# Expert outputs summed by an accumulating scatter into residual rows in HBM, and a sixth place for expert weights

### What does this kernel compute?

```python
weights = (g_oh[:, :, None] * ew[:, None, :]).astype(x.dtype)      # two non-zero experts per row
y = jnp.zeros_like(x)
for g in range(N_GROUPS):
    hg = jax.nn.silu(jnp.einsum('nd,edf->nef', x, wg[g])) * jnp.einsum('nd,edf->nef', x, wu[g])
    y = y + jnp.einsum('nef,efd->nd', hg * weights[:, g, :, None], wd[g])
...
x = x + ga2 * _hier_moe(h, w_rg, b_rg, w_re, b_re, w_eg, w_eu, w_ed)
...
y_prompt = _rms_norm(xp, g_final) * (1.0 + scp) + shp
y_sample = _rms_norm(xs, g_final) * (1.0 + scs) + shs
```

### What was edited?

`y_dram` with two places per row becomes `sum_dram` with one. While the second norm is taken, ScalarE's queue stores each prompt tile of `x_r` into it, and the 8 sample rows are zeroed from a block of zeros. Each expert's scatter then adds to these rows (`compute_op=ALU.add`), with the same row numbers as the gather, so that the second table of row numbers is gone (two of its VectorE operations per choice, a third of the columns of the table product). As two scatters may touch one row, a scatter is issued only when the one before it has landed. At the end a tile is one load of 512 KB of finished residual rows; the additions in VectorE are gone. As `x_r` is free after its store, gate and up of a sixth expert go there (`R_x`), and its down matrix in two halves elsewhere; a place is loaded again for the expert six further on.

```diff
-        y_dram = nc.dram_tensor("expert_rows_scratch", [4 * (T + B), D // 2], F32, kind="Internal").ap()
+        sum_dram = nc.dram_tensor("sum_rows_scratch", [2 * (T + B), D // 2], F32, kind="Internal").ap()
...
-            + [(view(R_sc, 0, [2048]), view(R_kv, 6144, [2048]), view(R_kv, 8192, [2048]))]
+            + [(view(R_sc, 0, [2048]), view(R_kv, 6144, [2048]), view(R_kv, 8192, [2048])),
+               (view(R_x, 0, [2048]), view(R_x, 2048, [2048]), None)]
+        split_down = [view(R_p, 0, [D]), view(R_t, 2048, [D])]
...
-        WSLOTS = 5
+        WSLOTS = 6
...
+                if t < NT:
+                    act.dma_start(sum_dram[t * 2 * P:(t + 1) * 2 * P, :].rearrange("(p a) d -> p (a d)", a=2),
+                                  x_r[:, t, :]).then_inc(S["vec_loaded"], 16)
...
             for t in range(NT):
-                act.wait_ge(S["x1_ready"], t + 6)
-                step(nc.scalar.activation(junk2[:, :], x_r[:, t, :], ACT.Square, accum_out=ssq[:, t:t + 1]))
+                act.wait_ge(yg_loaded[t], 32)
+                step(nc.scalar.activation(junk2[:, :], y_g[t][:, 0, :], ACT.Square, accum_out=ssq[:, t:t + 1]))
...
-                    step(V.tensor_scalar(one(9, a, b), tok2[:, a:b], 2.0, 2.0 * c - FAR, ALU.mult, ALU.add))
-                    for k, v in ((1, 9), (2, 7 + c)):
-                        V.tensor_tensor(vals[:, c, a:b, k * NE:(k + 1) * NE], oh[:, c, a:b, :], wide(v, a, b, NE), ALU.mult)
+                    V.tensor_tensor(vals[:, c, a:b, NE:2 * NE], oh[:, c, a:b, :], wide(7 + c, a, b, NE), ALU.mult)
...
-            def last_residual(t):
-                y = y_g[t][:, 0, :]
-                dve.wait_ge(yg_loaded[t], 32)
-                step(V.tensor_tensor(x_r[:, t, :], x_r[:, t, :], y, ALU.add))
-                V.tensor_tensor(x_r[:, t, :], x_r[:, t, :], y_g[t][:, 1, :], ALU.add).then_inc(S["x1_ready"], 1)
...
             def scatter(s, col):
-                return pool.indirect_dma_start(y_dram, bass.IndirectOffsetOnAxis(col, 0), y_e[s][:, :], None,
-                                               bounds_check=4 * (T + B) - 1, oob_is_err=False)
+                return pool.indirect_dma_start(sum_dram, bass.IndirectOffsetOnAxis(col, 0), y_e[s][:, :], None,
+                                               bounds_check=2 * (T + B) - 1, oob_is_err=False, compute_op=ALU.add)
...
                     pool.wait_ge(S["y_ready"], e - 4 + 3)
-                    scatter(e % 4, s_idx[:, e - 4:e - 3]).then_inc(y_stored[e % 4], 16)
+                    if e == 4:
+                        pool.wait_ge(S["vec_loaded"], 16 * (6 + NT + 2))
+                    else:
+                        pool.wait_ge(y_stored[(e - 1) % 4], 16 * ((e - 5) // 4 + 1))
+                    scatter(e % 4, g_idx[:, e - 4:e - 3]).then_inc(y_stored[e % 4], 16)
...
             gate_up(4, 4)
+            sp.wait_ge(S["h2_ready"], 5)
+            sp.wait_ge(S["vec_loaded"], 16 * (6 + NT + 2))
+            gate_up(5, 5)
             sp.wait_ge(S["mod_scaled"], 6)
             down(4, 4)
+            sp.wait_ge(S["mod_spread"], 14)
+            sp.wait_ge(S["tabs_done"], 1)
+            down(5, 5)
             for e in range(WSLOTS, NE):
-                sp.wait_ge(S["gu_done"], e - 4)
+                sp.wait_ge(S["gu_done"], e - WSLOTS + 1)
                 gate_up(e, e % WSLOTS)
-                sp.wait_ge(S["y_done"], e - 4)
+                sp.wait_ge(S["y_done"], e - WSLOTS + 1)
                 down(e, e % WSLOTS)
...
-                sp.dma_start(y_g[t][:, :, :].rearrange("p a d -> p (a d)"), tok_rows(t * P, P)).then_inc(yg_loaded[t], 16)
+                rows = sum_dram[2 * t * P:2 * (t + 1) * P, :].rearrange("(p a) d -> p (a d)", a=2)
+                sp.dma_start(y_g[t][:, 0, :], rows).then_inc(yg_loaded[t], 16)
```

More of the change, by code:

```diff
@@ L217, in build @@
         slot_is = view(R_t, 2048, [2, 5, P])
-        vals = view(R_sc, 2048, [2, 5, 3 * NE])
+        vals = view(R_sc, 2048, [2, 5, 2 * NE])
         oh = view(R_sc, 3008, [2, 5, NE])
@@ L241, in build @@
         mark = view(R_m, 96, [1])
-        s_idx = view(R_m, 64, [NE]).bitcast(I32)
         exp_w = [tuple(view(r, lo, [2048]) for lo in (0, 2048, 4096)) for r in (R_q, R_kv, R_w, R_cm)] \
-            + [(view(R_sc, 0, [2048]), view(R_kv, 6144, [2048]), view(R_kv, 8192, [2048]))]
+            + [(view(R_sc, 0, [2048]), view(R_kv, 6144, [2048]), view(R_kv, 8192, [2048])),
+               (view(R_x, 0, [2048]), view(R_x, 2048, [2048]), None)]
+        split_down = [view(R_p, 0, [D]), view(R_t, 2048, [D])]
         x_e = [view(R_t, i * 512, [512]) for i in range(4)]
@@ L310, in gate_wait @@
             s, n = e % WSLOTS, e // WSLOTS + 1
-            return (gate_loaded[s], 32 * n) if s < 4 else (unit_loaded[0], UNITS + 32 * n)
+            return ((gate_loaded[s], 32 * n) if s < 4 else (unit_loaded[0], UNITS + 32 * n) if s == 4
+                    else (a_loaded[0], 16 * 7 + 32 * n))
         def down_wait(e):
             s, n = e % WSLOTS, e // WSLOTS + 1
-            return (down_loaded[s], 16 * n) if s < 4 else (unit_loaded[1], UNITS + 16 * n)
+            return ((down_loaded[s], 16 * n) if s < 4 else (unit_loaded[1], UNITS + 16 * n) if s == 4
+                    else (a_loaded[1], 16 * 6 + 32 * n))
         ADA_AFTER = {0: (1, 3, 5, 7), 1: (1, 3, 5, 7), 2: (0, 1, 2, 3, 4, 5, 6, 7)}
@@ L903, in tables @@
                         m = P if t < NT else B
-                        last = nc.tensor.matmul(bank[2][:, 0:3 * NE], slot_is[0:m, c, t, :], vals[0:m, c, t, :],
+                        last = nc.tensor.matmul(bank[2][:, 0:2 * NE], slot_is[0:m, c, t, :], vals[0:m, c, t, :],
                                                 start=(c == 0 and t == 0), stop=(c == 1 and t == NT))
@@ L994, in down @@
             def down(s, xs):
-                dw = exp_w[s][2].rearrange("p (k n) -> p k n", k=2)
                 for k in range(2):
+                    dw = split_down[k] if s == 5 else exp_w[s][2][:, k * D:(k + 1) * D]
                     for half in range(2):
                         last = nc.tensor.matmul(bank[4 + xs][half * SLOTS:(half + 1) * SLOTS, :], hid_t[xs][:, k, :],
-                                                dw[:, k, half * 512:(half + 1) * 512], start=(k == 0), stop=(k == 1))
+                                                dw[:, half * 512:(half + 1) * 512], start=(k == 0), stop=(k == 1))
                 return last
@@ L1422, in _ @@
             act.wait_ge(S["y_all"], 1)
-            for b in range(B):
-                mine = y_dram[4 * (T + b):4 * (T + b + 1), :].rearrange("(a h) (s c) -> (h s) a c", a=2, c=P)
-                act.dma_start(y_s[B * b:B * (b + 1), :, :], mine).then_inc(yg_loaded[4], 16)
+            act.dma_start(y_s[:, 0, :], sum_dram[2 * T:2 * (T + B), :].rearrange("r (s c) -> (r s) c", c=P))\
+                .then_inc(yg_loaded[4], 16)
             for t in range(NT):
-                act.wait_ge(S["x1_ready"], t + 6)
-                step(nc.scalar.activation(junk2[:, :], x_r[:, t, :], ACT.Square, accum_out=ssq[:, t:t + 1]))
+                act.wait_ge(yg_loaded[t], 32)
+                step(nc.scalar.activation(junk2[:, :], y_g[t][:, 0, :], ACT.Square, accum_out=ssq[:, t:t + 1]))
                 nc.scalar.activation(ssq[:, t:t + 1], ssq[:, t:t + 1], ACT.Sqrt, bias=eps[:, 0:1], scale=1.0 / D)\
@@ L1891, in read_tables @@
                 V.tensor_scalar(g_idx[:, :], bank[2][:, 0:NE], far_half[:, 0:1], None, ALU.add)
-                V.tensor_scalar(s_idx[:, :], bank[2][:, NE:2 * NE], far_half[:, 0:1], None, ALU.add)
                 rows = bank[2][:, 0:NE]
-                V.tensor_copy(weights[:, :], bank[2][:, 2 * NE:3 * NE]).then_inc(S["half_ready"], 1)
+                V.tensor_copy(weights[:, :], bank[2][:, NE:2 * NE]).then_inc(S["half_ready"], 1)
                 dve.wait_ge(S["half_ready"], done + 1)
@@ L2043, in last_norm @@
                 y = y_g[t][:, 1, :]
-                step(V.scalar_tensor_tensor(y, x_r[:, t, :], rstd[:, t:t + 1], scf_p[:, :], ALU.mult, ALU.mult))
+                step(V.scalar_tensor_tensor(y, y_g[t][:, 0, :], rstd[:, t:t + 1], scf_p[:, :], ALU.mult, ALU.mult))
                 V.tensor_tensor(y, y, shf_p[:, :], ALU.add).then_inc(S["fin_ready"], 1)
@@ L2050, in sample_residual @@
                 dve.wait_ge(S["x_loaded"], 48)
-                dve.wait_ge(yg_loaded[4], 16 * B)
-                step(V.tensor_tensor(y_s[:, 0, :], y_s[:, 0, :], y_s[:, 1, :], ALU.add))
+                dve.wait_ge(yg_loaded[4], 16)
                 step(V.tensor_tensor(y_s[:, 0, :], y_s[:, 0, :], ga, ALU.mult))
@@ L2062, in sample_norm @@
                 V.tensor_tensor(y_s[:, 1, :], y_s[:, 1, :], rows_s[:, 2, :], ALU.add).then_inc(S["h_row_ready"], 1)
-            last_residual(0)
-            last_residual(1)
+            sample_residual()
             last_norm(0)
-            sample_residual()
-            last_residual(2)
             last_norm(1)
-            last_residual(3)
             last_norm(2)
```

(25 more changed lines are left out.)

### Where does the old version spend its time?

How to read it: one execution, slowest core, us unless ns; L and a number is a source line. 1 busy time by engine, 2 the same in 40 slices (tenths; PEclk the granted TensorE clock), 3 DMA queues, 4 the chain that set the end, 5 groups by cost and what they waited for, 6 DMA issues and landing times.

```text
span 898.3 us, 9756 instructions
## 1 busy us (share of the span) xinstructions
PE 764.2 (85%) x3872; PEld 361.6 (40%) x3872; DVE 532.6 (59%) x659; ACT 171.3 (19%) x359; POOL 260.4 (29%) x271
## 2 busy tenths in 40 slices
PE   4979999789999999998997897858999888879720
PEld 1623333234444443334432434335555555545400
DVE  3196896878489997598799812561333222222238
ACT  3200211021131233132301210322111111111002
POOL 2462124334244342222355400002232212212100
PEclk9889999999999995585599798658999999999975
DMA  8999599998988999999989937655999999999733
GB/s 347 396 409 406 208 352 362 416 417 339 369 306 293 385 376 419 386 399 419 370 307 416 421 122 302 258 214 196 410 408 410 411 409 411 410 410 406 282 151 155
DMA packets 67140, 311.80 MB, mean 347 GB/s; under 512 B 12195, under 2 KB 12687, under 8 KB 42006
## 3 DMA queue, kind: packets, MB, share of 16 engines
q1 hardware_dynamic: 39994, 161.11, 45.6%
q0 software_dynamic: 24496, 145.65, 41.1%
q10 hardware_dynamic: 2604, 4.40, 1.3%
HBM read 304.42 MB, written 14.98 MB: 356 GB/s over the span
## 4 chain that ended last, share of the span: by engine, by line
PE 42%; DMA 25%; DVE 22%; issue 5%; SPq 3%; ACT 2%; POOL 1%; ACTq 0%; POOLq 0%; DVEq 0%
PE bank L556 8%; DVE R_kv L1512 6%; PE bank L974 6%; DMA R_kv<-in_w_expert_up_dram 5%; DVE R_sc L1514 5%; PE bank L521 4%; DMA R_kv<-in_cache_v_dram,kv_index 4%; PE bank L811 3%; PE bank L998 3%; DMA R_w<-in_w_expert_up_dram 3%; DMA R_q<-in_w_expert_up_dram 3%; DMA R_cm<-in_w_ada_dram 3%; DMA R_cm<-in_w_expert_up_dram 3%; PE bank L394 2%; DMA R_kv<-in_w_ada_dram 2%
## 5 line engine op out<-in xcount | busy, mean ns | idle before, releaser
L556 PE MATMUL bank<-R_h,R_w 128*128 128x512 f32 x320 | 145.2, 603 | 0.0
L1514 DVE TENSOR_REDUCE R_sc<-R_kv 128x32 f32<-128x2048 f32 x61 | 139.5, 2286 | 2.1
L2132 POOL DMA_INDIRECT R_kv<-in_cache_k_dram,kv_index x61 | 86.2, 1413 | 171.0 <-DVE R_sc L1514 102.5
L1512 DVE TENSOR_TENSOR R_kv<-R_kv,R_m 128x2048 f32<-128x2048 f32 x53 | 121.3, 2289 | 16.0 <-DMA R_kv<-in_cache_k_dram,kv_index 15.9
L2132 POOL DMA_INDIRECT R_kv<-in_cache_v_dram,kv_index x59 | 64.8, 1098 | 125.5 <-DVE R_sc L1514 65.6
L556 PEld LDWEIGHTS bank<-R_h,R_w 128*128 128x128 f32 x320 | 59.3, 192 | 76.5 <-issue 75.4
L2194 POOL DMA_INDIRECT expert_rows_scratch<-R_h,R_m x32 | 32.1, 1004 | 186.6 <-DVE R_h L1988 186.6
L521 PE MATMUL bank<-R_kv,R_sc 128*8 128x512 f32 x472 | 72.9, 705 | 12.9 <-DMA R_kv<-in_cache_v_dram,kv_index 12.9
L1979 DVE COPY R_h<-bank 128x128 f32<-128x128 f32 x32 | 9.3, 292 | 103.0 <-PE bank L990 103.0
L1983 DVE SCALAR_TENSOR_TENSOR R_h<-bank,R_m 128x512 f32<-128x512 f32 x32 | 24.0, 751 | 72.1 <-PE bank L998 72.1
L976 PE MATMUL bank<-R_kv,R_h 128*64 128x256 f32 x208 | 49.0, 390 | 0.0
(11 more groups left out here) (377 smaller groups left out, 1267.5 us busy)
## 6 DMA issues: line engine op xcount, KB each, us to landing
R_cm<-in_w_ada_dram SPq DMA_DIRECT2D x19, 1024.0 KB, 9.5
R_kv<-in_w_expert_up_dram SPq DMA_DIRECT2D x13, 1024.0 KB, 22.9
R_kv<-in_w_expert_down_dram SPq DMA_DIRECT2D x13, 1024.0 KB, 22.5
R_w<-in_w_in_dram SPq DMA_DIRECT2D x12, 1024.0 KB, 11.8
R_w<-in_w_ada_final_dram SPq DMA_DIRECT2D x8, 1024.0 KB, 9.5
R_q<-in_w_expert_gate_dram SPq DMA_DIRECT2D x7, 1024.0 KB, 16.1
R_q<-in_w_expert_up_dram SPq DMA_DIRECT2D x7, 1024.0 KB, 22.6
R_q<-in_w_expert_down_dram SPq DMA_DIRECT2D x7, 1024.0 KB, 21.8
```

The source lines that it names most:

```text
L556: last = nc.tensor.matmul(out, l, r, start=(k == 0), stop=(k == KD - 1))
L1512: V.tensor_tensor(keys[:, :, :], keys[:, :, :], spread(q, [P, CH, HW]), ALU.mult).then_inc(S["k_products"], 1)
L1514: V.reduce_sum(scores[:, b, s * CH:(s + 1) * CH, :], keys.rearrange("p r (h d) -> p r h d", h=H), AX.X)\
L2132: pool.indirect_dma_start(kv_flat[ring_slot[g]][:, :], None, k_rows if kind == "k" else v_rows, bass.IndirectOffsetOnAxis(kv_index[:, n:n ...
```

### What were the times without the change?

| what | value |
|---|---|
| time, median of 3 | 896.72 us (895.13 to 905.35) |
| span of the profiled execution | 898.3 us |
| PE busy | 764.2 us (85%) |
| DVE / ACT / POOL busy | 532.6 / 171.3 / 260.4 us |
| moved by DMA | 311.80 MB, mean 347 GB/s |
| chain that ended last | PE 42%, DMA 25%, DVE 22%, issue 5%, SyncE's queue 3% |

### What was expected?

The prediction took the expert stage to be bound by the weight stream from about 624 us; 896.7 + 2.5 (stage later) - 8 (end shorter) + 0.8 gave 892 us, with a range of 881 to 925 us.

### Did it help?

Change in run time: +1.7%.

The changed kernel takes 912.65 us (911.45 to 918.2) against 897.65 us for the kernel before in the same comparison: the ratio is 1.0168, 95% interval 1.0118 to 1.0219. It is slower by about 15 us, where 892 us had been forecast.

The account below looks back on a forecast made before the run.

Parts of the forecast that it names:

- margin of "about 1 us": Expert stage: scatters, each issued after the one before landed (6.6 us median), still fit one per 7.7 us.
- strongest rival: Scatters in order: adding lengthens landing by 2 us to 8.6 us, 28 us more, 920 us; slower by over 1% 0.37.
- the stage bound by the weights: Expert stage from about 624 us: weight stream is the limit, DMA engines full at 410 GB/s between 680 and 750 us.
- 0.8 us that no sentence accounts for: Last term of the sum, +0.8 us; smaller tables were said to save about 1 us, extra stores to cost about that.
- The weight stage "2.5 us later": End of the expert stage: sixth place saves 7.7 us, the adding's reads cost 10.4 us, so about 2.5 us later.
- The reading for the adding: Expert stage: accumulating scatters must also read 4.26 MB in the full stretch, 10.4 us at 410 GB/s.
- The sixth place, put at 7.7 us: Expert weights: 3.15 MB move from the full stretch into the half idle one before it, saving 7.7 us.
- The end "8 us shorter": After the experts: additions gone 9.9 us, first load 3.5 instead of 4.91 us, last scatter 1.5 us longer; gain 8 us.

### Why was the prediction wrong?

**Main cause.** The changed kernel is slower because each accumulating scatter waits until the one before has landed, and a turn of this chain is longer than the time that the stage has for an expert. While the weights streamed, a landing took 8.26 us on average and the next scatter started 0.85 us behind it: 24 turns of 9.11 us each, where the kernel before took 7.70 us per expert on average. With the order taken away and the adding kept (scatters in turn to four tensors) the ratio to the kernel before went from 1.0168 to 0.9958, so 19 us hang on the order. With the adding taken away and the order kept it went to 0.9817, with both taken away to 0.979. Counted from this last kernel, the order alone costs 0.003 of the time, within the noise, the adding alone 0.017, and the two together 0.038.

**The step that failed.** The sum behind the forecast of 892 us put the order among scatters at nothing. It took it as the likeliest case that they would still fit into the 7.7 us of an expert, with a margin of "about 1 us" over a landing of 6.6 us. The margin was mis-sized in two ways. It left out the time from one landing to the start of the next scatter, 0.85 us: plain scatters in order measured 7.52 us per expert, against 7.50 us without the order, so with a landing of 6.6 us the margin was already all but used up. And it let the adding lengthen no landing but the last one, by 1.5 us, which would have exceeded the margin by itself; measured under the stream were 8.26 us on average, where the median before was 6.6 us. So where the sum had the stage end 2.5 us later, the way from first to last scatter took 20.3 us more. The trace of before would have shown the gap between what a scatter waits for and its start: in its chain VectorE's last product is done at 863.62 us and the last scatter starts at 864.39 us, 0.77 us later.

```profile
862.86 0.76 DVE R_h L1988
863.68 0.49 issue
864.16 0.22 POOLq L2219
864.39 2.60 DMA expert_rows_scratch<-R_h,R_m
```

**The rival and its price.** The prediction described this very mechanism as its strongest rival, at 920 us, and gave slower by over 1% a chance of 0.37. It priced 31 turns of 8.6 us, 28 us. That the price was near is partly luck: turns were longer (9.11 us), but the order bound only until the weights were in, and the last scatters followed each other in about 5 us. The 31 steps took 20.3 us more.

**A reading that was off.** The prediction had the stage bound by the weights from about 624 us on. In the trace of before TensorE was busy all 36.0 us from 644 to 680 us, on weights that were already in their places, and scatters started 6.62 us apart; only from 705 us on did weights set the pace, at 8.60 us per expert. The average of 7.70 us hides this. Without the order the adding kernel had the same two paces, 6.61 and then 9.08 us. A turn of 9.11 us thus loses nothing against the later pace; it loses the lead of the first experts. When the weights were in, some 220 us after the first scatter, 7 scatters were still to start with the order and 4 without it.

**The rest of the sum.** It was close. Without the order the kernel came out at 0.9958 of the kernel before, -3.8 us, where the sum had said -4.7 us. Part of this closeness has no ground: the sum adds 0.8 us that no sentence accounts for, 10.4 less 7.7 us are 2.7 and not 2.5 us, and the end's terms as listed (9.9 and 1.4 us less, 1.5 us more) give 9.8 us, which were put at 8 for additions hidden behind loads. The terms:

- The weight stage "2.5 us later": 242.2 against 238.8 us between first and last scatter, +3.4 us. The reading for the adding, put at 10.4 us by its bytes, was 9.7 us (242.2 against 232.5 us with plain scatters, both without the order). The sixth place, put at 7.7 us, was 8.1 us in this stage (250.3 us with five places, adding, without the order).
- What the sum lacked: the sixth place's load made the first gather land after 6.62 instead of 3.50 us, so that its worth for the whole kernel was 4.9 us by the medians, 1 to 9 us by the intervals (ratio 1.0012 with five places, 0.9958 with six, both without the order). In the changed kernel with its order five places measured the same as six (1.0132 against 1.0168, the intervals overlap).
- The end "8 us shorter": 25.7 against 33.9 us, -8.2 us, with a last landing 2.0 us longer (1.5 had been put) and a first load of 3.60 us (3.5 had been put).

**Others ruled out.** That the adding slows the stream far beyond its bytes: without the order it costs 11.9 us in all, last landing included. That gathers stuck in GpSimd's queue were the cost: issued one expert earlier, the turns stayed at 9.09 us and the ratio at 1.013.

On the need for the order itself, the Trainium skill ("DMA: Bandwidth & Descriptors", section "Rules for kernel authors") says that an accumulating DMA reads its destination and writes it later with nothing holding the bytes in between, and that one must wait for the earlier DMA's semaphore. No run here shows what is lost without it; all kernels either waited or wrote to separate tensors. Separate tensors keep to the rule too, but the sum over four of them at the end was left out of the runs, so what a complete kernel of that kind would take was not measured.

### What carries over to other kernels?

Where transfers have to follow one another, their chain is a pipeline stage of its own: its period is the landing time under the load of that stage plus the time from a landing to the next start, and this, not the landing alone, is to be set against the time that the stage has for each item, from its first to its last. A stage can run fast on data fetched ahead and slowly afterwards; a chain with one even period that is longer than the average of the two is the pace. A margin that is used up already with plain transfers can't take an operation that adds a read. Something that relieves another resource (here a sixth place for weights, worth about 5 us without the order) gave nothing measurable once the chain was the pace.

### What did the runs show of the hardware?

- A scatter that adds (up to 128 half rows of 2 KB, 65 of them valid on average) keeps GpSimd 1.58 us instead of 1.01 us. The last one, when the weights are in and the DMA engines mostly idle (share 0.27, in the kernel before 0.14), lands after 4.6 us instead of 2.6 us. The Trainium skill ("DMA: Bandwidth & Descriptors", section "Anatomy of one DMA") gives a fit of 2.0 us plus the bytes over 436 GB/s for one transfer from GpSimd; by that, as an estimate, the plain one with some 133 KB takes 2.3 us, near the 2.6 us measured.
- In the median of all 32, most of them under the full stream, the plain scatter lands after 6.6 us, with or without the order, and the adding one after 7.9 us in order and 8.4 us without. The load, not the order, makes the landing long.
- The adding shows in the DMA queue as 64 packets more per scatter and in no byte more; a page's GB/s then understates what the engines do (395 GB/s in the kernel after from 680 to 750 us, at the same share of 1.02 at which the kernel before moved 410 GB/s). As an estimate, 133 KB read per turn of 9.11 us are 15 GB/s, just what is missing.
